# Hybrid attention and recurrence block: first loads laid out in parts, no warm-up matmuls, row sums ahead of the I projection

### What does this kernel compute?

```python
h = rmsnorm(x, norm1_w)                       # x: 2048 x 1024, float32
qa, ka, va, qb, fb, ib, gb = split(h @ w_in)  # 512, 128, 128, 512, 512, 512, 512 columns
ya = sliding_window_attention(qa, ka, va)     # QK-norm, partial rotary, sinks, 2 chunks of 64
fg = lb + (1 - lb) * sigmoid(fb)              # gated linear recurrence, 4 heads of 128
# state = fg * state + (1 - fg) ib ; yb = rmsnorm(silu(qb) . state) * silu(gb)
x = x + concat(ya, yb) @ w_out
gate, up = split(rmsnorm(x, norm2_w) @ w_gate_up)   # 2 x 2816
x = x + (silu(gate) * up) @ w_down
```

### What was edited?

The four first chunks of weights get a second copy in device memory, in which each of their 16 parts (128 rows of 2 KB) is contiguous, and x of round 0 one in which each tile of 128 rows is. The constants are loaded in two pieces: the eight columns of the first norm's weight at the start, the rest behind the parts of F. The seven warm-up matmuls go. The step `ss` of the next round moves from the end of a round to the place behind `fev` (the evacuation of F by VectorE), which is ahead of the I projection.

```diff
-WARM_UP = 7
+WARM_UP = 0
 
-CONST_WIDTH = {"ident": P, "n1w": KT, ...
+CONST_WIDTH = {"n1w": KT, "ident": P, ...
 
         else:
             add(*[("fev", r, p) for p in pairs])
+        if not last:
+            add(("ss", r + 1))
         add(*own.get((r, 1), []))
         add(("proj", "I", r))
 ...
             add(("st", r - 1))
-        if not last:
-            add(("ss", r + 1))
         add(*own.get((r, 3), []))
 
         def load_part(name, k):
-            sp.dma_start(w_raw[SLOT[name]][:, PART[k]], dram["w"][CHUNKS.index(name), :, PART[k]]).then_inc(first_w_loaded[name][k], 16)
+            sp.dma_start(w_raw[SLOT[name]][:, PART[k]], dram["w_first"][FIRST.index(name), k]).then_inc(first_w_loaded[name][k], 16)
 
-        sp.dma_start(consts[:], dram["consts"]).then_inc(consts_in, 16)
+        sp.dma_start(consts[:, 0:KT], dram["consts"][:, 0:KT]).then_inc(n1w_in, 16)
 ...
                     for part, (k0, k1) in enumerate(FIRST_X):
-                        sp.dma_start(x_raw[s][:, k0:k1, :], dram["xT"][r, :, k0:k1, :]).then_inc(first_x_loaded[part], 16)
+                        sp.dma_start(x_raw[s][:, k0:k1, :], dram["x_first"][k0:k1].rearrange("k p t -> p k t")).then_inc(first_x_loaded[part], 16)
                         for k in range(k0, k1):
                             load_part(FIRST[k // KH], k % KH)
+                    sp.dma_start(consts[:, KT:], dram["consts"][:, KT:]).then_inc(consts_in, 16)
 ...
-        act.wait_ge(consts_in, 16)
+        act.wait_ge(n1w_in, 16)
 ...
-        dve.wait_ge(consts_in, 16)
+        dve.wait_ge(n1w_in, 16)
 ...
+        "w_first": np.stack([chunk(name).reshape(P, KH, -1).transpose(1, 0, 2) for name in FIRST]),
 ...
+            "x_first": turned[core].transpose(1, 0, 2),
-            "xT": np.stack([turned[core - r] if r <= core else empty for r in range(ROUNDS)]),
+            "xT": np.stack([turned[core - r] if r <= core else empty for r in range(1, ROUNDS)]),
```

More of the change, by code:

```diff
@@ L76 @@
 N_SLOTS = 10
-CONST_WIDTH = {"ident": P, "n1w": KT, "gnw": 1, "qk_weight_T": 2, "qk_weight": 2 * ROPE, "sink": N_KV * 4, "lb": 2 * HG,
+CONST_WIDTH = {"n1w": KT, "ident": P, "gnw": 1, "qk_weight_T": 2, "qk_weight": 2 * ROPE, "sink": N_KV * 4, "lb": 2 * HG,
                "rope": (TT + 1) * 2 * ROPE, "penalty": CHUNK}
@@ L476, in build_in @@
     gu_bank = [st_bank] + [misc[(MISC_AT[("h2", 0, 1), ""] + i) % N_MISC] for i in range(N_MISC)]
-    consts_in, causal_in = sem("consts_in"), sem("causal_in")
+    n1w_in, consts_in, causal_in = sem("n1w_in"), sem("consts_in"), sem("causal_in")
     w_loaded = [sem(f"w_loaded{s}") for s in range(N_SLOTS)]
@@ L589, in _ @@
                         sp.wait_ge(pj_full, proj_done("G", 0))
-                    sp.dma_start(x_raw[s][:], dram["xT"][r]).then_inc(x_loaded[s], 16)
+                    sp.dma_start(x_raw[s][:], dram["xT"][r - 1]).then_inc(x_loaded[s], 16)
             elif kind == "xmload":
@@ L694, in _ @@
                 r = step[1]
+                if r == 0:
+                    act.wait_ge(consts_in, 16)
                 ps = wait_misc(act, step)
@@ L1200, in _ @@
                 r = step[1]
+                if r == 0:
+                    dve.wait_ge(consts_in, 16)
                 dve.wait_ge(squared, len(FIRST_X) + r)
```

### What does the profiler show before the change?

The page is one execution under the profiler, slowest core; times in us unless marked ns, Lnnn a source line. Parts: engine busy times, 40 slices in busy tenths (PEclk is TensorE's granted clock), DMA queues, the critical chain, the costliest instruction groups (busy, mean ns, idle before and its releaser), DMA issues.

```text
span 510.7 us, 7593 instructions; the slowest of 8 cores (506.2 to 510.7 us)
## 1 busy us (share of the span) xinstructions
PE 489.6 (96%) x3018; PEld 433.5 (85%) x3018; DVE 316.5 (62%) x478; ACT 271.4 (53%) x447; POOL 21.1 (4%) x34
## 2 busy tenths in 40 slices
PE   3898999998999999989999999999999999999997
PEld 1887899998898999879899888988888888888885
DVE  1586743589668286964856637668774665556613
ACT  2458553557755274666667753665655354535511
POOL 2200000000000003100000010000000000000000
PEclk9999999999999999999999999999999999999999
DMA  6994425020200202010003584653366436644002
GB/s 95 237 336 176 165 97 209 27 82 1 82 2 1 83 2 82 2 64 19 1 2 114 210 294 166 227 185 120 128 249 235 159 119 228 247 164 163 4 1 82
DMA packets 11554, 62.07 MB, mean 122 GB/s; under 512 B 1280, under 2 KB 1792, under 8 KB 4864
## 3 DMA queue, kind: packets, MB, share of 16 engines
q1 hardware_dynamic: 11520, 61.59, 35.4%
HBM read 60.54 MB, written 1.05 MB: 121 GB/s over the span
## 4 chain that ended last, share of the span: by engine, by line
PE 53%; issue 35%; ACT 3%; DMA 2%; POOLq 2%; DVEq 2%; SPq 1%; DVE 1%; POOL 0%; ACTq 0%
PE misc L947 12%; PE pj L878 8%; PE pj L879 8%; PE pj L880 8%; PE misc L948 6%; PE st_bank L947 4%; DMA x_raw<-xT 2%; PE st_bank L948 2%; POOLq L618 2%; SPq L567 1%; DVEq L1227 1%; DVEq L1252 1%; PE st_bank L992 1%; PE misc L1131 1%; PE misc L982 1%
## 5 line engine op out<-in xcount | busy, mean ns | idle before, releaser
L1183 DVE TENSOR_TENSOR w_lo<-w_raw,w_hi 128x2048 fp32r<-128x2048 f32 x44 | 99.6, 2289 | 44.7 <-ACT w_hi L669 44.7
L878 PE MATMUL pj<-x_hi,w_hi 128*128 128x256 f32 x320 | 93.6, 292 | 8.3 <-DVE w_lo L1197 8.2
L947 PE MATMUL misc<-h_lo_hi,w_hi 128*128 128x512 f32 (+1 forms) x272 | 95.3, 395 | 0.0
L879 PE MATMUL pj<-x_lo,w_hi 128*128 128x256 f32 x320 | 91.5, 286 | 0.0
L880 PE MATMUL pj<-x_hi,w_lo 128*128 128x256 f32 x320 | 91.4, 286 | 0.0
L669 ACT ACTIVATE w_hi<-w_raw 128x2048 fp32r<-128x2048 f32 x44 | 82.5, 1904 | 9.2 <-DMA w_raw<-w 9.0
L948 PE MATMUL misc<-h_lo_hi,w_lo 128*128 128x256 f32 (+1 forms) x272 | 75.4, 277 | 0.0
L878 PEld LDWEIGHTS pj<-x_hi,w_hi 128*128 128x128 f32 x320 | 62.3, 195 | 11.2 <-DVE w_lo L1197 10.1
L878 PE MATMUL pj<-w_hi,x_hi 128*128 128x512 f32 (+1 forms) x168 | 64.2, 382 | 1.4 <-DVE f_o L1226 1.4
L880 PE MATMUL pj<-w_hi,x_lo 128*128 128x512 f32 (+1 forms) x168 | 63.0, 375 | 0.0
L879 PE MATMUL pj<-w_lo,x_hi 128*128 128x512 f32 (+1 forms) x168 | 62.9, 374 | 0.0
(11 more groups left out here) (197 smaller groups left out, 736.4 us busy)
## 6 DMA issues: line engine op xcount, KB each, us to landing
w_raw<-w SPq DMA_DIRECT2D x44, 1024.0 KB, 6.8
x_raw<-xT SPq DMA_DIRECT2D x7, 1024.0 KB, 4.8
w_raw<-w SPq DMA_DIRECT2D x16, 256.0 KB, 9.8
x_mid<-x_own SPq DMA_DIRECT2D x1, 1024.0 KB, 5.9
y<-x_mid SPq DMA_DIRECT2D x4, 256.0 KB, 2.2
x_raw<-xT SPq DMA_DIRECT2D x3, 256.0 KB, 10.2
n2w<-n2w SPq DMA_DIRECT2D x1, 512.0 KB, 6.8
x_raw<-xT SPq DMA_DIRECT2D x2, 128.0 KB, 7.6
```

Of the source, the lines that this page charges most:

```text
L878: pe.matmul(to, still[0], moving[0], start=start, stop=False, skip_group_check=True)
L879: pe.matmul(to, still[0], moving[1], start=False, stop=False, skip_group_check=True)
L947: pe.matmul(halves[:, :, rows], still_hi, h2_both[:, :, k, rows], start=start, stop=False, skip_group_check=True)
L1183: dve.tensor_tensor(w_lo[s][:], w_raw[s][:], w_hi[s][:].bitcast(F32), ALU.subtract).then_inc(w_ready, 1)
```

### What were the times without the change?

| | us |
|---|---|
| Time, median of 3 runs (lowest, highest) | 512.7 (512.41, 513.13) |
| The profiled execution's own time | 512.84 |
| Its span on the slowest core | 510.7 |
| TensorE busy with matmuls | 489.6 (96%) |
| VectorE busy | 316.5 (62%) |
| ScalarE busy | 271.4 (53%) |
| GpSimd busy | 21.1 (4%) |

### Did it help?

Change in run time: +6.3%.

| | us |
|---|---|
| Time after, median of 6 runs (lowest, highest) | 547.71 (544.22, 560.39) |
| Time before, median of the 6 runs beside it | 512.91 |
| Ratio, 95% interval | 1.0634, 1.0593 to 1.0676 |
| Profiled execution after: its own time, its span | 544.22, 542.1 |
| TensorE busy with matmuls (before 489.6) | 511.7 (94%) |

The kernel is about 32 us slower, more than the forecast's range allowed. TensorE does less work than before (the seven warm-up matmuls are gone) and is yet busy 22 us longer, so its matmuls must have become slower; and its busy share fell, so it also waits more. Both show.

The account below looks back on a forecast made before the run. TensorE, busy for 96% of the span and running in order, was taken to bound the kernel. The sum was 512.7 + 22 - 5 - 3 = 526.7 us, given as 527.5 us for a possible clock fall, range 518 to 537.

Parts of the forecast that it names:

- The waits: Row sums ahead of I: TensorE waits for VectorE's reduction, four rounds about 4.4 us, two about 2.4, 22 us in all.
- What is given back: TensorE's 2.4 us of waits for the inverse roots and perhaps 2.5 us of small waits go: 5 us less.
- The clock behind the waits: A fall of the clock in a gap of over 4 us could add a few us; 0.8 us in the sum.
- The head: First loads: constants out of the way and contiguous parts shorten TensorE's 8.2 us wait; 3 us less, between 0 and 6.
- The warm-up: At the head, the warm-up matmuls ended well before the first split weights came and are worth nothing.

### Why was the prediction wrong?

**The main cause.** The kernel became slower because TensorE, which bounds it, now meets the row sums of the next round before VectorE has reduced the squares. It stands still six times, 17.4 to 20.9 us in all by core, and behind the long waits its granted clock is near 0.5 for 5 to 6 us. Moving the row sums alone, with the old loads, took 541.75 us against 513.06. Filling the same waits with unneeded matmuls, so that the clock stayed at 1.00, took 528.59. So of the 28.7 us, 13.2 were the lower clock and 15.5 the waiting, net of what it gave back. Putting the row sums 5.5 us later, between the halves of the projection I, took 514.04 us: no wait for them over 0.6 us, no loss. Against this stand 8.2 us won by the new loads, and on most cores some 10 us lost again to a second lowering of the clock, to 0.81.

**The steps that failed.** The waits were forecast rightly; the clock was not. The half clock behind the waits stood in the sum with 0.8 us and cost 13.2. The new loads were counted as a gain alone, with nothing for a lowered clock; with them most cores ran about 160 us at 0.81, which made the slowest core end about 10 us later. The gain of the loads was itself forecast too small, 3 us where 8.2 were measured, so that it hid part of the other two.

**The waits: right.** It was forecast that the reduction hangs on work that starts in the same round, so that the wait comes back every time: 22 us in six waits, the long ones about 4.4 us. On the core with the highest clock they were 20.9 us, two of 2.36 and 2.14 us and four of 3.90 to 4.17 us; on the slowest core 18.6 us.

**What is given back: right.** 5 us were forecast. With the clock kept up, the waits of 20.9 us came to 15.5 us of time, so 5.4 us came back. In the trace of that kernel the waits for the inverse roots (2.4 us before) and most of the small ones are gone: outside the head, and without those for the row sums, 1.6 us are left of 6.6.

**The clock behind the waits: seen, and mis-sized.** The forecast allowed "a few us" and put 0.8 us into its sum. It was 13.2 us. The trace of before had no such pauses once TensorE was running, but it did show matmuls at half pace: those of 256 columns started 0.21 us apart behind the 6 us pause at the head and 0.12 us apart later (TensorE, start us, duration us, instruction):

```profile
12.32 0.41 PE L879 MATMUL pj<-x_lo,w_hi 128*128 128x256 f32 x1
12.53 0.41 PE L880 MATMUL pj<-x_hi,w_lo 128*128 128x256 f32 x1
...
117.25 0.28 PE L879 MATMUL pj<-x_lo,w_hi 128*128 128x256 f32 x1
117.37 0.28 PE L880 MATMUL pj<-x_hi,w_lo 128*128 128x256 f32 x1
```

The slow pace lasted for some 23 matmuls, until 17.5 us. (The granted clock reads 1.00 in this stretch, so only the pace shows it.) An estimate from these rows is 23 times 0.09 us, about 2 us for a tail and 12 us for six: the sum to work out. After the change, on the core with the higher clock, the 6 us behind the wait that ended at 122.4 us had a granted clock of 0.57, that is mostly the 1.2 GHz level, after 4.17 us without a matmul; from 128.5 us on it was 1.00, the 2.4 GHz level (busy time by windows on core 1, the granted clock third from the end):

```profile
122.50:128.50 6.00, 6.00 (x18) 4.91 (x19) 4.14 (x9) 4.56 (x7) 0.79 (x1) 0.57 0.00 0
128.50:131.00 2.50, 2.50 (x13) 2.06 (x13) 2.34 (x6) 1.36 (x4) 0.00 (x0) 1.00 0.00 0
```

The Trainium skill says, in "TensorE: Matmul & The Clock Gate", section "What's actually happening", that the array falls back to 1.2 GHz when it has been idle and that activity releases it again; the traces here agree, with 0.50 to 0.57 in the 6 us behind three of the long waits and 1.00 after that on this core.

**The head: right in direction, mis-sized.** 3 us were forecast, 0 to 6 at most, and 8.2 us were gained: with the new loads and the row sums back in their old place, the kernel took 504.85 us when no clock was lowered. The 3 us were an estimate with no row under it, and too small: by core and run the first product starts at 7.1 to 8.3 us with the new loads in place of 10.0 to 12.5, some 4 us earlier in the mean, and the later parts come in time as well, so that the three further waits for split weights, 2.1 us, went too. The last 2 us or so of the 8.2 are not traced to rows. In the first 10 us a core moved 173 to 187 GB/s with the new loads, in place of 63 to 134. How much of that is due to the contiguous parts and how much to the constants moved behind them was not tried.

**The warm-up: nearly right.** It was held to be worth nothing. Leaving out only the warm-up made the kernel before 1.0021 times as long (1.0007 to 1.0036), about 1 us.

**The lowered clock from 18 us on: not foreseen.** With the terms measured so far the changed kernel comes to 513.1 + 15.5 + 13.2 - 8.2 = 533.6 us, which is still inside the forecast's range of 518 to 537 us. Cores 0 and 1 of its profiled execution bear that out: they end at 532.9 and 531.5 us, and the time is about 2 us over the span. But the other six cores ran about 160 us at 0.81, the slowest ended at 542.1 us, 10.6 us after core 1, and the time is that of the slowest core. On cores 2 to 5 it starts near 18 us, ahead of any wait for a row sum, and a kernel with the new loads and the row sums in their old place shows a lowered clock as well: 5 executions of 6, and 3 of 5 with the warm-up back. Over everything that was timed, at least one pair of cores was held back, with a mean clock under 0.96, in 14 of 17 executions with the new loads and in 7 of 60 with the old ones (one of the 7 told by its time of 526.44 us alone). So the new loads bring it on, without the moved row sums and with or without the warm-up. Whether the waits add to it is open: on cores 6 and 7 it starts only at about 133 us, some 10 us after the end of a wait for row sums, and with both parts of the change 16 of 24 pairs of cores were held back over six executions, against 11 of 44 over eleven executions with the new loads and no such wait. By what the loads do it is not shown. TensorE now runs from its first product without a pause while the transfers run at 317 to 339 GB/s and the splits go on, where before it paused three more times for weights; but no kernel was run with the new loads and those pauses put back, and in the execution of 504.85 us all eight cores went through the same stage, from 10 to 30 us without a pause and at 308 to 346 GB/s, at a clock of 1.00. So this stage does not bring it on every time, and the cause stays open.

The same page of the Trainium skill, section "Seeing it yourself", describes a peak-current limiter that takes a die to 13/16 of the clock once three of its cores run dense matmuls. The level fits, 0.81; but here pairs of cores were held, with cores 0 and 1 free through 18 to 60 us while 2 and 3 of the same die were at 0.81, and most executions of the kernel before ran all eight cores, TensorE busy for 96% of the span, at 0.985 or more. There the measurement decides.

### What carries over to other kernels?

When a small step of the bounding engine is moved forward, look up when its operand is ready in the rows of before; if the step comes first, add to each wait the stretch at half clock behind it, which here was nearly as dear as the wait (13.2 us beside 15.5). A place 5.5 us later in the same round cost nothing. And a gain at the head can be taken back by the clock: read the granted clock of every core over several executions before a faster first stage is counted as won, since here the new loads alone gave 504.85 us in one execution of six and 519.24 us or more in the others.

### What did the runs show of the hardware that was not expected?

- The long lowering of the granted clock, to 0.81 where it was traced, came by pairs of cores (0 and 1, 2 and 3, 4 and 5, 6 and 7), not by dies. In one execution with the new loads alone only cores 6 and 7 were at 0.942 and ended at 517 us, when the six others were at 0.998 or more and ended at 502.2 us or sooner.
- The lowering lasted about 160 us and then ended with TensorE as busy as before: on cores 2 to 5 from about 18 to 178 us, on cores 6 and 7 from about 133 to 297 us, at 0.81 but for the dips to half clock behind waits, and 1.00 afterwards but for such dips. With the new loads alone one held pair cost 14.4 to 16.7 us of time (519.24 to 521.52 us against 504.85).
- Matmuls on data that nobody needs made a kernel 13.2 us faster, from 541.75 to 528.59 us, by keeping TensorE's clock up through waits of 2 to 4 us.
- Parts of the same size, 128 rows of 2 KB, moved faster at the start: 173 to 187 GB/s in the first 10 us against 63 to 134 GB/s, with the layout and the order of the constants changed together.
